# The norm factor moved from the down units into the up half of the inner activations

### What is the reference?

```python
def rms_norm(x, gain):
    xf = x.astype(jnp.float32)
    y = xf * lax.rsqrt(jnp.mean(xf * xf, axis=-1, keepdims=True) + NORM_EPS)
    return (y * gain.astype(jnp.float32)).astype(x.dtype)

def swiglu_ffn(x, norm_g, w_gate, w_up, w_down):
    h = rms_norm(x, norm_g)
    return x + (jax.nn.silu(h @ w_gate) * (h @ w_up)) @ w_down
```

### What does the change do?

A down unit is no longer scaled by `rstd`; it is added to the trunk by one operation that reads the banks and `x`. In place of that, both halves of the up values in `T[1]` are multiplied by `rstd` in place (`up_scale`), one after the second-half difference (`c22_sum`) and one after the first-half difference and the next weight splits (`c21_sum`, `ahead(n + 5)`). In the first hidden tile of a layer the second half is scaled after `rstd` has been read. The waits of TensorE on `y_scaled` become waits on `unit_read`, which the addition gives.

```diff
--- before.py
+++ after.py
@@ -401,7 +401,7 @@
         h_full, n_ready, hp_hi, hp_lo = sem("h_full"), sem("n_ready"), sem("hp_hi"), sem("hp_lo")
         p1_kept, u2_kept, p7_kept = sem("p1_kept"), sem("u2_kept"), sem("p7_kept")
         c11_sum, c21_sum, c22_sum, gate_scaled = sem("c11_sum"), sem("c21_sum"), sem("c22_sum"), sem("gate_scaled")
-        y_scaled = sem("y_scaled")
+        up_scaled = sem("up_scaled")
         sq_ready, sq_summed, sum_zeroed = sem("sq_ready"), sem("sq_summed"), sem("sum_zeroed")
         colsum_done, root_done, inv_done = sem("colsum_done"), sem("root_done"), sem("inv_done")
         bc_done, bc_read = sem("bc_done"), sem("bc_read")
@@ -928,13 +928,9 @@
                 done = FT * layer
                 for c, tiles in enumerate(CHUNKS):
                     n0 = BASE[f"gate_up{layer}{c}"]
-                    units = KT * (len(CHUNKS) * layer + c)
 
                     def after_units(which):
-                        if c == 0:
-                            pe.wait_ge(unit_read, reads(n0 - 2 + which))
-                        else:
-                            pe.wait_ge(y_scaled, units - 1 + which)
+                        pe.wait_ge(unit_read, reads(n0 - 2 + which))
 
                     for i in range(tiles):
                         pair_products(layer, done + i, n0 + PRODUCTS * i, after_units if i == 0 else None)
@@ -972,7 +968,7 @@
                         down_tiles(1, 0, tiles)
                     for j in range(2, KT):
                         pe.wait_ge(lo_split, n - KT + j + 1)
-                        pe.wait_ge(y_scaled, units + j - 1)
+                        pe.wait_ge(unit_read, reads(n + j - 2))
                         if layer == 0 or c < len(CHUNKS) - 1:
                             down_tiles(j, 0, tiles)
                         elif j < KT - 1:
@@ -1824,7 +1820,7 @@
 
             def last_tile(n):
 
-                f, units = KT - 1, 2 * KT * len(CHUNKS)
+                f = KT - 1
                 for h in range(2):
                     tokens = slice(h * HALF, (h + 1) * HALF)
                     if h:
@@ -1833,14 +1829,11 @@
                     else:
                         dve.wait_ge(last_half, 3)
                         dve.wait_ge(unit_read, reads(n - 1))
-                    dve.tensor_tensor(T[1][:, tokens], down_banks(1, f)[:, h, :], rstd[:, h, :], ALU.mult).then_inc(
-                        y_scaled, 1)
-                    dve.wait_ge(y_scaled, units + h)
-                    dve.tensor_tensor(x[:, f, tokens], x[:, f, tokens], T[1][:, tokens], ALU.add).then_inc(
+                    dve.tensor_tensor(x[:, f, tokens], down_banks(1, f)[:, h, :], x[:, f, tokens], ALU.add).then_inc(
                         unit_read if h else x_half, 1)
                 first_copied(KT - 1)
 
-            def down(layer, c, q, r=None, gain=None, pair=None):
+            def down(layer, c, r=None, gain=None, pair=None):
 
                 stored = layer == 1 and c == len(CHUNKS) - 1
                 for f in range(KT):
@@ -1849,14 +1842,8 @@
                         last_tile(n)
                         break
                     dve.wait_ge(unit_done, n + 1)
-                    if f:
-                        dve.wait_ge(unit_read, reads(n - 1))
-                    else:
-                        dve.wait_ge(act_lo, q + 1)
-                    dve.tensor_tensor(two(T[1][:, :]), down_banks(layer, f), rstd[:, :, :], ALU.mult).then_inc(
-                        y_scaled, 1)
-                    dve.wait_ge(y_scaled, KT * (len(CHUNKS) * layer + c) + f + 1)
-                    dve.tensor_tensor(x[:, f, :], x[:, f, :], T[1][:, :], ALU.add).then_inc(unit_read, 1)
+                    dve.wait_ge(unit_read, reads(n - 1))
+                    dve.tensor_tensor(two(x[:, f, :]), down_banks(layer, f), two(x[:, f, :]), ALU.add).then_inc(unit_read, 1)
                     last = r is not None and f == KT - 1
                     if stored and f:
                         first_copied(f - 1)
@@ -1875,6 +1862,11 @@
                     dve.wait_ge(act_hi, q + 1)
                     dve.tensor_tensor(acts[:, i, 1, :], T[1][:, :], acts[:, i, 0, :].bitcast(F32),
                                       ALU.subtract).then_inc(act_lo, 1)
+
+                def up_scale(q, h):
+                    dve.wait_ge(c21_sum if h == 0 else c22_sum, q + 1)
+                    tokens = slice(h * HALF, (h + 1) * HALF)
+                    dve.tensor_tensor(T[1][:, tokens], T[1][:, tokens], rstd[:, h, :], ALU.mult).then_inc(up_scaled, 1)
 
                 for c, tiles in enumerate(CHUNKS):
                     for i in range(tiles):
@@ -1896,27 +1888,31 @@
                         dve.tensor_tensor(T[1][:, HALF:], T[3][:, 0:HALF], banks[:, xb, 0:HALF], ALU.subtract).then_inc(c22_sum, 1)
                         if q % FT == 0:
                             inverse(CHAIN[f"ffn{layer}"])
+                        if q % FT:
+                            up_scale(q, 1)
                         ahead(n + 4)
                         if q % FT == 0:
                             g = CHAIN[f"ffn{layer}"]
                             dve.wait_ge(bc_done, broadcasts(g))
                             dve.tensor_copy(rstd[:, :, :], misc_ps[:, 1:3, 0:HALF]).then_inc(bc_read, 1)
                             dve.wait_ge(bc_read, broadcasts(g))
+                            up_scale(q, 1)
                         dve.wait_ge(u2_kept, q + 1)
                         dve.wait_ge(unit_done, n + 6)
                         dve.tensor_tensor(T[1][:, 0:HALF], banks[:, zb, 0:HALF], T[2][:, HALF:], ALU.subtract).then_inc(c21_sum, 1)
                         dve.wait_ge(c11_sum, q + 1)
                         dve.tensor_tensor(T[0][:, 0:HALF], T[0][:, 0:HALF], rstd[:, 0, :], ALU.mult).then_inc(gate_scaled, 1)
                         ahead(n + 5)
+                        up_scale(q, 0)
                         dve.wait_ge(unit_done, n + 7)
                         dve.tensor_tensor(T[0][:, HALF:], banks[:, xb, 0:HALF], rstd[:, 1, :], ALU.mult).then_inc(gate_scaled, 1)
                         ahead(n + 6)
                         dve.wait_ge(silu_done, q + 1)
-                        dve.wait_ge(c21_sum, q + 1)
+                        dve.wait_ge(up_scaled, 2 * (q + 1))
                         dve.tensor_tensor(T[1][:, :], T[0][:, :], T[1][:, :], ALU.mult).then_inc(prod_done, 1)
                     done += tiles
                     tile_lo(done - 1, tiles - 1)
-                    down(layer, c, done - 1, *(nxt if c == len(CHUNKS) - 1 and nxt else ()))
+                    down(layer, c, *(nxt if c == len(CHUNKS) - 1 and nxt else ()))
 
             project("ab_out", 0)
             ffn(0, pairB, (2, "c", pairA))
```

### What does the profiler show before the change?

The page is one execution under the profiler, slowest core; times in us unless marked ns, Lnnn a source line. Parts: engine busy times, 40 slices in busy tenths (PEclk is TensorE's granted clock), DMA queues, the critical chain, the costliest instruction groups (busy, mean ns, idle before and its releaser), DMA issues.

```text
span 1641.6 us, 23808 instructions
## 1 busy us (share of the span) xinstructions
PE 1607.0 (98%) x9444; PEld 1557.7 (95%) x9444; DVE 1046.7 (64%) x1620; ACT 662.7 (40%) x1068; POOL 81.1 (5%) x50
## 2 busy tenths in 40 slices
PE   7999999999999999999999999999999999999998
PEld 6999889989999999999999888798999999999998
DVE  5433665676786577477654666677767747756764
ACT  4432224453343144144442566555424414423431
POOL 3000100000000000000122112000000000000000
PEclk9999999999999999999999999999999999999999
DMA  4122002121222222222223211022222321221222
GB/s 138 52 58 58 26 14 77 52 77 49 81 77 68 61 78 74 69 65 71 71 69 89 61 46 42 12 87 55 65 73 70 84 71 52 71 84 52 77 77 79
DMA packets 197294, 108.12 MB, mean 66 GB/s; under 512 B 5536, under 2 KB 195104, under 8 KB 197184
## 3 DMA queue, kind: packets, MB, share of 16 engines
q1 hardware_dynamic: 195520, 104.61, 22.6%
q0 software_dynamic: 288, 1.57, 0.3%
q10 hardware_dynamic: 1376, 0.42, 0.1%
HBM read 99.51 MB, written 3.15 MB: 63 GB/s over the span
## 4 chain that ended last, share of the span: by engine, by line
PE 93%; DVE 4%; ACT 1%; issue 1%; DMA 0%; SPq 0%; DVEq 0%; ACTq 0%
PE unit_ps L567 15%; PE unit_ps L569 14%; PE unit_ps L568 14%; PE unit_ps L867 13%; PE unit_ps L869 13%; PE unit_ps L868 12%; PE unit_ps L1034 2%; PE misc_ps L732 1%; PE misc_ps L1001 1%; PE misc_ps L567 1%; PE misc_ps L569 1%; PE misc_ps L568 1%; PE unit_ps L760 1%; PE misc_ps L718 1%; PE unit_ps L765 1%
## 5 line engine op out<-in xcount | busy, mean ns | idle before, releaser
L867 PE MATMUL unit_ps<-h_pair,w_hi 128*128 128x384 f32 x1232 | 412.9, 335 | 6.1 <-ACT t L1342 3.7
L869 PE MATMUL unit_ps<-h_pair,w_lo 128*128 128x384 f32 x1232 | 411.7, 334 | 0.0
L868 PE MATMUL unit_ps<-h_pair,w_hi 128*128 128x384 f32 x1232 | 411.6, 334 | 0.0
L567 PE MATMUL unit_ps<-pair_b,w_hi 128*128 128x384 f32 x960 | 322.8, 336 | 6.5 <-DVE w_lo L1483 5.1
L569 PE MATMUL unit_ps<-pair_b,w_lo 128*128 128x384 f32 x960 | 320.9, 334 | 0.0
L568 PE MATMUL unit_ps<-pair_b,w_hi 128*128 128x384 f32 x960 | 320.9, 334 | 0.0
L867 PEld LDWEIGHTS unit_ps<-h_pair,w_hi 128*128 128x128 f32 x1232 | 231.3, 188 | 8.8 <-ACT t L1342 5.0
L868 PEld LDWEIGHTS unit_ps<-h_pair,w_hi 128*128 128x128 f32 x1232 | 231.3, 188 | 0.0
L869 PEld LDWEIGHTS unit_ps<-h_pair,w_lo 128*128 128x128 f32 x1232 | 231.3, 188 | 0.0
L567 PEld LDWEIGHTS unit_ps<-pair_b,w_hi 128*128 128x128 f32 x960 | 180.3, 188 | 8.8 <-DVE w_lo L1483 6.3
L1119 ACT ACTIVATE w_hi<-w_raw 128x1024 fp32r<-128x1024 f32 (+3 forms) x83 | 78.7, 948 | 257.5 <-PE unit_ps L569 195.6
(11 more groups left out here) (251 smaller groups left out, 2070.1 us busy)
## 6 DMA issues: line engine op xcount, KB each, us to landing
w_raw<-in_w_gate SPq DMA_DIRECT2D x22, 512.0 KB, 4.0
w_raw<-in_w_up SPq DMA_DIRECT2D x22, 512.0 KB, 5.2
w_raw_more<-in_w_gate SPq DMA_DIRECT2D x22, 512.0 KB, 4.0
w_raw_more<-in_w_up SPq DMA_DIRECT2D x22, 512.0 KB, 5.3
w_raw<-in_w_down SPq DMA_DIRECT2D x24, 384.0 KB, 3.6
w_raw_more<-in_w_down SPq DMA_DIRECT2D x24, 384.0 KB, 3.5
w_raw<-in_ab_w_in SPq DMA_DIRECT2D x16, 512.0 KB, 4.0
w_raw<-in_c_w_in SPq DMA_DIRECT2D x12, 512.0 KB, 3.8
```

The source lines that it names most:

```text
L567: pe.matmul(out, w_hi, m_hi, start=start, stop=False)
L867: pe.matmul(out, hi, m_hi, start=starts and k == 0, stop=False, skip_group_check=True)
L868: pe.matmul(out, hi, m_lo, start=False, stop=False, skip_group_check=True)
L869: last = pe.matmul(out, lo, m_hi, start=False, stop=k == HK - 1, skip_group_check=True)
```

### What were the times without the change?

| what | value |
|---|---|
| time, median of 3 runs | 1643.69 us (1640.1 to 1645.12) |
| span of the profiled execution | 1641.6 us |
| TensorE matmul busy | 1607.0 us, 98% |
| TensorE weight load busy | 1557.7 us, 95% |
| vector engine (DVE) busy | 1046.7 us, 64% |
| scalar engine (ACT) busy | 662.7 us, 40% |
| granted TensorE clock | 9 tenths or more in all 40 slices |
| chain that ended last | TensorE 93%, vector engine 4%, scalar engine 1%, issue 1% |
| one hidden tile (seven products) in the middle of a chunk | 14.56 us |

### What did the forecast say?

TensorE, busy 98% of the span, was taken to set the end. Six chunks cost 9 us, the layers' first chunks 4, gains took off 3: 10 us slower, 1653 us, between 1642 and 1663 us.

### Faster or slower?

Run time stayed within half a per cent, up by 0.29%.

| | before | changed |
|---|---|---|
| time, median of 19 runs | 1645.12 us | 1651.28 us |
| ratio to before, 95% interval | | 1.0029 (1.0019 to 1.0039) |
| span of the profiled execution | 1641.6 us | 1647.9 us |

The account below looks back on a forecast made before the run.

Parts of the forecast that it names:

- The predicted way: In a tile, two half scalings delay silu and the next copy by some 0.8 us; about 0.47 us is carried on.
- TensorE's reserve: At the copy of a product: about 1.2 us, used up after two tiles; following ones stall by 0.47 us each.
- A six-tile chunk: Stalls from the third tile until the last catches up: 1.5 us for each of six chunks, 9 us.
- The idle time that was no reserve: In a tile, the vector engine's waits for weight splits that waited for it (1.14 us) absorb nothing.
- the carry: Per tile of gate and up products, the delay passed on to the next tile: about 0.47 us.
- the first chunk of each layer: TensorE already waits for the copy there (3.7 us in four waits), so the cost is 2 us each.
- The gains: Down stage: perhaps 1 us at the trunk wait, 1 us at other transitions, half a microsecond behind the last unit.
- the wait for the trunk between the layers: Down stage: the single 2.0 us TensorE wait for the trunk shrinks by perhaps 1 us.
- all other joints: Transitions other than the trunk wait: 1 us gained in total.
- the outcome that it gave 0.70: Whole kernel slower by more than 0.3%, chance 0.70.
- The price of one operation: Vector engine, gate and up tiles: 547 ns per added half scaling, 88 in all, 48 us.
- The way to the other side: At the copy, the reserve is nearer 2 us and queues close up; only gains remain, about 1641 us.

### Why was the prediction right?

**The main cause.** The change made the kernel slower because two operations of 0.55 us were put into the tightest stretch of the vector engine's queue: between the first difference of a tile (`c22_sum`, the second up half) and the scaling of its second gate half, behind which silu and the next copies of partial products wait. The half scalings alone, added to the kernel before, made it 0.56% slower (1655.6 against 1646.87 us), 9.8 us in the profile from the first chunk of hidden tiles on; the one-operation add alone made it 0.33% faster (1639.81 us), 3.5 us in that part of the profile; the same half scalings moved behind the gate scaling, where the scalar engine computes silu, left the kernel 0.27% faster than before (1642.58 us), 1.5 us in that part.

**The predicted way.** The prediction said that the vector engine's whole work does not matter, that silu and the copy behind it come some 0.8 us later in a tile, that 0.34 us of this is absorbed, that the rest adds up until TensorE's reserve (the time by which the copy is ready before TensorE needs it, about 1.2 us) is used up after two tiles, and that the last tile of a chunk catches up. The mechanism is what the traces show. The gate half was scaled 0.92 us later; the copy came 0.76 us later and the product of silu and the up half 0.81 us. The first weight load that comes late in a six-tile chunk is in the third tile, by about 0.1 us; in the fourth to sixth tiles loads come some 0.3 us late at one copy and 0.16 to 0.2 us at another. The copy of the second tile, in all 1.15 us later than before, was not waited for; that of the third, 1.54 us later, was waited for 0.29 us: the reserve of about 1.2 us, an estimate, held. The vector engine caught up in the last tile of a chunk (14.1 us from the first difference in front to its own), and the joints, the stretches between chunks, did not grow behind six-tile chunks of one layer (60.39 us before and after). A six-tile chunk became 1.2 us longer, where 1.5 us was forecast.

**The idle time that was no reserve.** The vector engine sat idle for about 3 us of each 14.56 us tile (the idle times of one tile in the timeline before, summed). The prediction counted only the 0.34 us that ended on TensorE and left out the waits for weight splits that themselves followed the vector engine's own results. That reading held: waits of 1.43, 0.76 and 0.20 us for splits stand in the tile after as before, and the tile grew by 0.39 us although it had three times as much idle time as added work. A little more was absorbed than was counted. Between the product and the next first difference 0.43 us went, because the 0.34 us of idle time is counted from the end of the record in front, and an operation that does not wait starts 0.09 us before that end. Between the gate scaling and the product another 0.11 us went, where a split had been waited for. So the carry was 0.92 - 0.11 - 0.43 us, 0.38 by these numbers and 0.39 measured, and not the 0.47 forecast.

**The sizes that were off.** For the first chunk of each layer 2 us was forecast and 1.2 us measured. There the wait for the first tile's copy grew by 0.47 us (0.63 to 1.10 us, and 0.76 to 1.23 us in the second layer), about as much as with one half scaling alone, and the loads of the two tiles behind were late by 0.4 to 0.5 us each. So the cost was 9.7 us and not 13. The gains were 3.6 us; the prediction named 1, 1 and 0.5 us and put 3 into its sum. They were 1.0 us at each of three joints (behind both first chunks and between the layers) and 0.6 us at the end. The forecast had 1 us for the wait for the trunk between the layers, which fell from 2.0 to 1.0 us, and 1 us for all other joints; the two behind the first chunks gave 1.0 us each, since TensorE waits there for a weight split that stands behind scaling and add in the vector engine's queue (6.5 to 4.5 us in all). Together that is some 6 us by the profiles, 4.8 us by the ratio, about half of the 10 us forecast: in the range, on its lower side. That 1653 us lies only 1.7 us from the measured 1651.28 us is partly luck, as the kernel before measured 1645.12 us in 19 runs where the forecast had started from 1643.69. And 0.29% lies just within the 0.3% to which the prediction gave a chance of 0.24, not in the outcome that it gave 0.70; the interval, 0.19% to 0.39%, leaves open on which side of that bound the change is.

The price of one operation was sized well: 547 ns was taken for a half scaling, and 555 ns measured. The Trainium skill gives for fp32 additions of two tensors, in "VectorE: DVE Perf Modes", section "The TRN2 errata — SBUF-src ops pay a fixed extra latency per instruction", a duration of (N+151)/0.96 ns; an estimate by it is 557 ns for 384 elements and 957 ns for 768. The traces agree, also for multiplication and with one operand in PSUM: the half scalings took 555 ns and the adds 958 ns.

**The way to the other side.** The prediction's strongest way to no loss was that the reserve at the copy would hold and leave only the gains, about 1641 us. It did not hold with two half scalings per tile (26 weight loads waited for the copy, 4 before). With one half scaling, the second half's alone, it did (4 loads), and the time was 1641.96 us.

**What stays open.** With the half scalings moved behind the gate scaling, four joints were 0.33 us longer each than with the add alone; this is put down to the later low part of a chunk's last activations, by the program's order, and no run isolated it. The first half's scaling was not run alone. Why the medians show larger gains than the profiles from the first chunk on (5.4 against 3.5 us for the add alone) is not shown either.

### What carries over to other kernels?

Moving work off one stage is worth nothing where the bottleneck engine does not wait for it, and costs where it lands in front of something that engine will need; count the idle time that ends on the bottleneck engine as reserve, and not idle time that comes back from one's own results through another engine. A small shortfall per iteration does not show at once: it adds up until the reserve is gone, so look at the third and later iterations and at how many follow one another. Before giving up such a change, move the added operations to where their engine waits for another one anyway; here that turned 0.29% slower into 0.27% faster (from the first chunk on, 6.2 us of loss into 1.5 us of gain).

### What did the runs show that was not expected?

The stall in a tile was split over two copies of partial products, 0.29 and 0.16 us, and not taken at one: after a stall at the first copy, the second in the same tile still comes late against TensorE. An operation added to a full queue lengthened it by less than its own duration, 0.46 us for one of 0.55 us: the next independent operation starts before the record of the one in front ends (in the changed kernel at 1531.35 us, behind one that started at 1530.88 us and lasted 0.55 us). And the clean stretches repeat closely: the six-tile chunks of one kernel agree within 0.04 us, while the stretch ahead of the first chunk differed by 8 us among the kernels, so stages tell more than spans.
